# A one-core encoder step with a mixture of experts: x of the next expert split by whole banks, its norm weights multiplied in ahead of the scatter, and four passages in another order

## The chip, the core and the metric

The kernel runs on one core of a Trainium2 chip. The metric is the device time of one execution in microseconds (us). Five engines work in parallel and wait for each other by semaphores: TensorE (PE in the profile; PEld is its loading of weights), VectorE (DVE), ScalarE (ACT), GpSimd (POOL) and SyncE (SP). Matmul results go to PSUM, eight banks P0 to P7 of 512 f32 columns each; everything else lies in SBUF.

## The reference

Two streams, 256 prompt rows and 32 sample rows (288 together), of width 1024, go through a pooling layer with a dense SwiGLU, then through an attention layer, and last through a mixture of eight experts, two for each row. The part that matters here:

```python
def moe_swiglu(x, w_router, w_gu, w_down):
    logits = (x @ w_router).astype(jnp.float32)
    top_v, top_i = lax.top_k(logits, TOP_K)
    top_w = jax.nn.softmax(top_v, axis=-1)
    gates = jnp.sum(jax.nn.one_hot(top_i, N_EXPERTS, dtype=jnp.float32) * top_w[..., None], axis=-2)
    out = jnp.zeros(x.shape, jnp.float32)
    for e in range(N_EXPERTS):
        out = out + gates[..., e:e + 1] * swiglu(x, w_gu[e], w_down[e]).astype(jnp.float32)
    return out.astype(x.dtype)
...
            h = h + o @ w_o[i]
        u = rms_norm(h, g_ffn_norm[layer])
```

`x` of `moe_swiglu` is `u`: each row over its root mean square, times the norm weights `g_ffn_norm[1]`. Each expert has weights of 1024 x 5632 and 2816 x 1024.

## The kernel before

**Pieces.** The weights of an expert come as 33 pieces of 128x2048 f32 (1 MB each) through a ring of 11 places, loaded on SP's queue. Matmuls are wanted near f32's precision: every operand is split into a high and a low part of type fp32r, and `products` makes three products (high x high, low x high, high x low). `high(n)` on ACT writes the high part of piece n (`w_hi`, line 1439); `low(n)` on DVE writes the low part, the piece minus `w_hi` (`w_lo`, line 1974). Each part has three buffers (`AHEAD = 3`), so `high(n + 3)` waits until TensorE has finished piece n (semaphore `a_used`), and `low` waits for `high`. A piece is 12 matmuls 512 wide, or 24 that are 256 wide in the first unit. The order of an expert, as pieces: 0 gate 0, 1 up 0 (the narrow unit), 2 and 3 gate 1, 4 and 5 up 1, 6 down 0, and so on to 25 and 26 gate 5, 27 and 28 up 5, 29 and 30 down 4, 31 and 32 down 5. Behind an up unit, `product` on DVE multiplies gate and up, TensorE turns the result (`turn`), ACT and DVE split it (`hidden_high`, `hidden_low`: `hTh`, `hTl`), and the down pieces take it. An expert has at most 128 rows (a slot of `CAP`); further passes for fuller experts are in the code and not taken here.

**x of an expert.** GpSimd scatters the normed rows (`urows`) into DRAM by expert (line 600), two scatters for each of three row tiles, and loads one expert's rows (line 605) once the previous expert's are turned. Behind piece 18, `x_turn` on TensorE transposes the next expert's rows into P4 and P5 (eight chunks of 128 columns, line 1098). The high part `xh` and the low part `xl` of x have one buffer each, so they are written at the end of the expert, behind piece 28, the last that reads x: `rows_high` on ACT (line 1446) and `rows_low` on DVE (line 1982), eight operations of 128x128 each, since every chunk is multiplied by its own column of the norm weights (`g_ffn`).

**What sets the order.** Each engine's instructions stand in the order of its program, written out by hand; an engine waits at the head of its queue until the semaphore is there. The loop over experts is a loop in the instruction stream of every engine, seven rounds and the last expert unrolled. Ahead of it stands the attention's end (lines 1008 to 1023 on TensorE: transposes of scores, `s_turn`, and of keys, `keys_out`, then `out_products`, the products with `w_o`), and the router, whose small operations on DVE compute the rows' places (lines 2033 to 2047). At the very end, expert 7's result is not scattered: `y7_hi` and `y7_lo` (lines 1508 and 2054) split it, three matmuls bring it back to the rows, and DVE adds it to `htok` (line 2061), stored by SP (lines 486 and 488).

Of the kernel before, what the change touches and what calls it, by code (L numbers as in the profile page):

```python
# [10 lines left out]
D = 1024  # L11
# [50 lines left out]
assert NPIECE % RING == 0 and NPIECE % AHEAD == 0  # L62
SUM_AT = {10: 0, 13: 1, 16: 2, 26: 3, 28: 4, 30: 5}
# [6 lines left out]
def build_program(nc, ins, outs):  # L70
# [9 lines left out]
    with ctx:  # L80
# [62 lines left out]
        wf = sb("wf", [128, KC, H]); wr = sb("wr", [128, KC, NE])  # L143
        rms = sb("rms", [128, 2, TOK]); rstd = sb("rstd", [128, 2, TOK])
        negs = sb("negs", [128, PAST + NS]); negp = sb("negp", [128, NP])
# [112 lines left out]
        A_USED, SILU, HM, HTH, HTL, Y_ST = 3, 2, 2, 1, 1, 16  # L258
# [115 lines left out]
        def _(sp):  # L374
# [106 lines left out]
            for half in range(2):  # L481
                for t in range(3):
                    sp.wait_ge(S("y_done"), 3 * half + t + 1)
                    cols = slice(512 * half, 512 * half + 512)
                    if t < 2:
                        sp.dma_start(outs["y_prompt"][0, 128 * t:128 * t + 128, cols], htok[:, t, cols]).then_inc(S("y_out"), 16)
                    else:
                        sp.dma_start(outs["y_sample"][0, :, cols], htok[0:NS, 2, cols]).then_inc(S("y_out"), 16)
# [4 lines left out]
        def _(pool):  # L493
# [95 lines left out]
            pool.wait_ge(S("pvs_mm"), 4)  # L589
            pool.iota(slots_row, [[1, CAP]], base=0, channel_multiplier=0, allow_small_or_imprecise_dtypes=True)\  # L590
# [19 lines left out]

            def gather(n):
# [9 lines left out]
            pool.wait_ge(S("y_rows"), 16 * NE + Y_ST)  # L621
# [8 lines left out]
            for p in range(1, PASSES):  # L630
                with pool.If(n > p * CAP):
# [5 lines left out]
                    with pool.Fori(0, NE - 1) as e:  # L637
                        next_rows(e, e + p * NE, p)
                    pool.wait_ge(S("e_x"), 2 * NE * (p + 1))
                    pool.wait_ge(S("y_rows"), 16 * (NE * (p + 1) + y_before(p + 1)) + Y_ST)  # L640
# [8 lines left out]
        def _(pe):  # L649
# [12 lines left out]
            pe.wait_ge(S("const"), IDENT)  # L662
            for t in range(2):
# [344 lines left out]
            for j in range(4):  # L1008
                s_turn(j)
                if j < 2:  # L1010
                    keys_out(2 * j)
                    s_scores(j + 2)
                    s_values(j)
                    keys_out(2 * j + 1)
                elif j == 2:
                    s_values(2)
                else:
                    keys_out(4)
                    keys_out(5)
                    pe.wait_ge(S("wo_lo"), 1)  # L1020
                    pe.wait_ge(S("ps_exp"), 4)
                    out_products(0, range(KC - 2))
                    s_values(3)
# [22 lines left out]
            for d in range(KC):  # L1046
# [4 lines left out]
                m = out_products(d, range(KC) if d else range(KC - 2, KC))  # L1051
# [49 lines left out]
            def expert(it, p, last):  # L1101

                def matmuls(n):
# [29 lines left out]

                for n, (kind, u, q) in enumerate(PIECES):
                    if (kind, u, q) == ("gate", 0, 0):
                        pe.wait_ge(S("e_xl"), it * 2 + 2)
# [8 lines left out]
                    matmuls(n)  # L1145
# [34 lines left out]
        def _(act):  # L1180
# [212 lines left out]
            s_exp(2)  # L1393
            keys(1)
            s_copy(1)
            keys(2)
            o_high(0)
            s_exp(3)
            keys(3)
            s_copy(2)  # L1400
            o_high(1)
            wo_high(1)
            s_copy(3)
            keys(4)
            o_high(2)
            keys(5)
            o_high(3)
# [711 lines left out]
```

## Time and profile before

| | us |
|---|---|
| median of three runs | 1243.63 |
| lowest and highest | 1241.02, 1243.81 |
| the profiled execution | 1243.15 |
| its span, from the first to the last instruction | 1241.5 |
| busy: TensorE, DVE, ACT, GpSimd | 1198.6, 960.7, 786.1, 67.0 |
| span 384.0 to 420.5 (the attention's end) | 36.5, of which TensorE busy 30.0 |
| span 463.0 to 1229.0 (the eight experts) | 766.0, of which TensorE busy 753.7 |

The page of the profile gives, for each group of instructions, the time that its engine was busy and the time that the engine stood idle directly ahead of it, with the engine and line that ended the idle time. A timeline lists single instructions, with the same remark in brackets. A view by windows gives each engine's busy time in a stretch, and the clock that TensorE was granted there, as a share of 2.4 GHz.

### The profile page before, as it was taken

Reading aid. Unit: us, or ns where it says so; the run is one execution under the profiler, and the core shown is the slowest. Engines: PE = TensorE matmul, PEld = TensorE weight load, DVE = VectorE, ACT = ScalarE, POOL = GpSimd, SP = SyncE. Lnnn points to the kernel's source line nnn. Section 1 sums busy time; section 2 is a strip of 40 time slices with the busy share of each in tenths; the row PEclk is TensorE's granted clock in tenths of the full one; section 3 lists DMA queues with packets and bytes.
Section 4 is the critical chain, followed back from the end, with each engine's and each line's share of the span. In section 5 each row is a group of like instructions: output and inputs, shape, how many; then the busy total and the mean of one; then the engine's idle time right before and its main releaser. Section 6 shows DMA issues by size and latency. Waiting matters only on the chain.

```text
span 1241.5 us, 18169 instructions
## 1 busy us (share of the span) xinstructions
PE 1198.6 (97%) x6807; PEld 1040.7 (84%) x6809; DVE 960.7 (77%) x954; ACT 786.1 (63%) x809; POOL 67.0 (5%) x114
## 2 busy tenths in 40 slices
PE   7999999999998889999999999999999999999996
PEld 6999999988976877878878888888888888888884
DVE  7765566665755448898898888888888888888996
ACT  5533355643265258777777777777777777777772
POOL 3050200000000003000000000000000000001010
PEclk9999999999999999999999999999999999999999
DMA  9879993342332709999999999999999999999971
GB/s 295 267 255 410 405 358 136 104 168 79 126 108 102 241 35 374 395 385 384 381 385 366 379 379 359 373 381 368 386 381 357 388 379 357 387 363 353 397 267 42
DMA packets 175929, 374.19 MB, mean 301 GB/s; under 512 B 6529, under 2 KB 46529, under 8 KB 175870
## 3 DMA queue, kind: packets, MB, share of 16 engines
q1 hardware_dynamic: 165086, 335.89, 74.5%
q0 software_dynamic: 9536, 33.31, 6.9%
q10 hardware_dynamic: 1248, 4.22, 0.8%
q8 instruction: 36, 0.59, 0.2%
q14 instruction: 23, 0.19, 0.0%
HBM read 341.14 MB, written 32.25 MB: 301 GB/s over the span
## 4 chain that ended last, share of the span: by engine, by line
PE 86%; DVE 6%; ACT 3%; issue 3%; DMA 1%; SPq 0%; DVEq 0%; ACTq 0%
PE P L651 82%; ACT w_hi L1439 2%; DMA ring<-in_w_ffn_gu 1%; PE P L1131 1%; DVE w_lo L1974 1%; DVE xl L1982 1%; PE P L1098 0%; DVE hTl L2003 0%; PE P L903 0%; DVE hT L1998 0%; ACT w_hi L1375 0%; DVE ring L1623 0%; PE P L971 0%; DVE regD L2061 0%; PE P L843 0%
## 5 line engine op out<-in xcount | busy, mean ns | idle before, releaser
L1974 DVE TENSOR_TENSOR w_lo<-ring,w_hi 128x2048 fp32r<-128x2048 f32 x264 | 603.6, 2290 | 88.6 <-ACT w_hi L1439 87.8
L1439 ACT ACTIVATE w_hi<-ring 128x2048 fp32r<-128x2048 f32 x264 | 506.2, 1922 | 186.4 <-PE P L651 181.7
L651 PE MATMUL P<-w_hi,xh 128*128 128x512 f32 (+1 forms) x768 | 291.1, 379 | 4.6 <-DVE xl L1982 2.8
L651 PE MATMUL P<-w_hi,xl 128*128 128x512 f32 (+1 forms) x768 | 286.7, 373 | 0.0
L651 PE MATMUL P<-w_lo,xh 128*128 128x512 f32 (+1 forms) x768 | 286.4, 373 | 0.0
L651 PE MATMUL P<-uh,w_hi 128*128 128x288 f32 x720 | 214.8, 298 | 1.1 <-DVE ul L1613 0.7
L651 PE MATMUL P<-uh,w_lo 128*128 128x288 f32 x656 | 193.2, 294 | 0.0
L651 PE MATMUL P<-ul,w_hi 128*128 128x288 f32 x592 | 174.5, 295 | 0.0
L651 PEld LDWEIGHTS P<-w_hi,xh 128*128 128x128 f32 x768 | 145.5, 189 | 29.4 <-issue 3.0
L651 PEld LDWEIGHTS P<-w_hi,xl 128*128 128x128 f32 x768 | 145.4, 189 | 25.7
L651 PEld LDWEIGHTS P<-w_lo,xh 128*128 128x128 f32 x768 | 145.7, 190 | 23.7
L651 PE MATMUL P<-w_hi,hTh 128*128 128x512 f32 x352 | 138.7, 394 | 9.4 <-DVE hTl L2003 9.4
L651 PEld LDWEIGHTS P<-uh,w_hi 128*128 128x128 f32 x720 | 135.7, 189 | 3.5 <-issue 1.9
L651 PE MATMUL P<-w_hi,hTl 128*128 128x512 f32 x352 | 137.2, 390 | 0.0
L651 PE MATMUL P<-w_lo,hTh 128*128 128x512 f32 x352 | 137.1, 389 | 0.0
L651 PEld LDWEIGHTS P<-uh,w_lo 128*128 128x128 f32 x656 | 123.3, 188 | 0.0
L651 PEld LDWEIGHTS P<-ul,w_hi 128*128 128x128 f32 x592 | 111.1, 188 | 0.2
L651 PEld LDWEIGHTS P<-w_hi,hTh 128*128 128x128 f32 x352 | 66.1, 188 | 26.1 <-issue 11.6
L651 PEld LDWEIGHTS P<-w_hi,hTl 128*128 128x128 f32 x352 | 66.1, 188 | 14.0
L651 PEld LDWEIGHTS P<-w_lo,hTh 128*128 128x128 f32 x352 | 66.1, 188 | 13.3
L1588 DVE TENSOR_TENSOR w_lo<-ring,w_hi 128x2048 fp32r<-128x2048 f32 x21 | 48.1, 2292 | 25.6 <-ACT w_hi L1219 25.6
L1268 ACT ACTIVATE regE<-regE 128x288 f32<-128x288 f32 x22 | 9.8, 445 | 80.1 <-DVE regE L1690 80.1
(335 smaller groups left out, 1225.9 us busy)
## 6 DMA issues: line engine op xcount, KB each, us to landing
ring<-in_w_moe_gu SPq DMA_DIRECT2D x176, 1024.0 KB, 7.4
ring<-in_w_moe_down SPq DMA_DIRECT2D x88, 1024.0 KB, 7.3
ring<-in_w_ffn_gu SPq DMA_DIRECT2D x22, 1024.0 KB, 13.6
x_rows<-QS POOLq DMA_DIRECT2D x23, 512.0 KB, 12.7
ring<-in_w_ffn_down SPq DMA_DIRECT2D x4, 2816.0 KB, 31.7
y_rows<-QS POOLq DMA_DIRECT2D x19, 512.0 KB, 23.4
ring<-in_w_kvf SPq DMA_DIRECT2D x4, 2048.0 KB, 8.7
ring<-in_w_q SPq DMA_DIRECT2D x2, 2048.0 KB, 10.6
```

The costliest lines, as they stand in the source:

```text
L651: return pe.matmul(out, lhsT, rhs, start=start, stop=stop, **kw)
L1131: m = pe.transpose(P[2][:, 128 * f:128 * f + 128], hm[:, 128 * f:128 * f + 128], ident[:, :])
L1268: act.activation(sg[:, f % 2, :], sg[:, f % 2, :], ACT.Silu).then_inc(S("ffn_sg"), 1)
L1439: act.activation(w_hi[:, n % AHEAD, :], piece(n), ACT.Copy).then_inc(S("a_hi"), 1)
L1588: dve.tensor_tensor(ffn_part(w_lo, f), ffn_raw(f), ffn_part(w_hi, f).bitcast(F32), ALU.subtract)\
L1974: dve.tensor_tensor(w_lo[:, n % AHEAD, :], piece(n), w_hi[:, n % AHEAD, :].bitcast(F32), ALU.subtract)\
L1982: m = dve.scalar_tensor_tensor(xl[:, c, :], P[4 + half][:, CAP * (c % 4):CAP * (c % 4) + CAP], g_ffn[:, 1, c:c + 1], xh[:, c, :].bitcast(F ...
```

## The change

1. **By banks.** The norm weights are multiplied into the rows before the scatter: `scatter_rows` on DVE replaces ACT's scaling of `urows`, with the weights as a row `g_moe` broadcast by a load on GpSimd's queue. So `rows_high` and `rows_low` need no weights and become one operation of 128x512 for each half. On ACT they stand behind pieces 27 and 28. On DVE the first half stands behind `product(5)`, and the second at the end of the expert, behind the last `low`. TensorE waits for the first half ahead of piece 0 and for the second at its chunk 4.
2. **The first expert** keeps the old form for its own x, is written out ahead of the loop on ACT and DVE, and takes up the three `scatter_rows` and the small operations of the router (`destinations`, `places`, `gates`). ACT loads its tables ahead of x's split. ACT's copies of y stand behind `high`, half by half, and the store of y goes to GpSimd's queue.
3. **The attention's end** is in another order on TensorE, ACT and DVE.
4. **The end.** The last two pieces run half by half (`ending`), and ACT issues the stores of the sample.
5. Fourteen transposes of the identity stand at the start of TensorE's program.

```diff
+URO = {3: 0, 5: 1, 7: 2}
...
@@ -479,13 +483,10 @@
             for half in range(2):
-                for t in range(3):
+                for t in range(2):
                     sp.wait_ge(S("y_done"), 3 * half + t + 1)
...
@@ -587,6 +588,7 @@
             pool.wait_ge(S("pvs_mm"), 4)
+            pool.dma_start(g_moe[:, :], ins["g_ffn_norm"][1:2].to_broadcast([128, D])).then_inc(S("g_row"), 16)
...
             with pool.Fori(0, NE - 1) as e:
                 next_rows(e, e, 0)
+                store_rows(e, e, 0)
+            store_rows(NE - 1, NE - 1, 0)
...
@@ -660,6 +672,8 @@
             pe.wait_ge(S("const"), IDENT)
+            for _ in range(14):
+                pe.transpose(P[7][:, 0:128], ident[:, :], ident[:, :])
...
@@ -1005,22 +1019,28 @@
+            s_turn(2)
+            keys_out(2)
+            pe.wait_ge(S("wo_lo"), 1)
+            pe.wait_ge(S("ps_exp"), 3)
+            out_products(0, range(0, 2))
+            s_values(2)
+            s_turn(3)
+            keys_out(3)
+            out_products(0, range(2, 4))
+            s_values(3)
+            keys_out(4)
+            out_products(0, range(4, 6))
+            keys_out(5)
+            out_products(1, range(0, 6))
...
@@ -1119,6 +1139,8 @@
                             c = ks * q + j
+                            if (kind, u, c) == ("gate", 0, 4):
+                                pe.wait_ge(S("e_xl"), it * 2 + 2)
...
+                def ending():
+
+                    n = last_of("down", 5)
+                    piece_split(pe, it, n)
+                    for half in range(2):
+                        for f in range(4):
+                            hi, lo_ = w_hi[:, (n - 1 + f // 2) % AHEAD, :], w_lo[:, (n - 1 + f // 2) % AHEAD, :]
+                            at = 1024 * (f % 2) + 512 * half
+                            m = products(P[(3, 6)[half]][:, :],
+                                         three(hTh[:, 1, f, :], hTl[:, 1, f, :], hi[:, at:at + 512], lo_[:, at:at + 512]),
+                                         False, f == 3)
...
                     if (kind, u, q) == ("gate", 0, 0):
-                        pe.wait_ge(S("e_xl"), it * 2 + 2)
+                        pe.wait_ge(S("e_xl"), it * 2 + 1)
...
+            def rows_high(num, halves=(0, 1)):
+                for half in halves:
                     act.wait_ge(S("e_x"), num * 2 + (half + 1))
-                    for c in range(4 * half, 4 * half + 4):
-                        m = act.activation(xh[:, c, :], P[4 + half][:, CAP * (c % 4):CAP * (c % 4) + CAP], ACT.Copy,
-                                           scale=g_ffn[:, 1, c:c + 1])
-                    m.then_inc(S("e_xh"), 1)
...
+                    act.activation(xh[:, 4 * half:4 * half + 4, :].rearrange("p c n -> p (c n)"), P[4 + half][:, :], ACT.Copy)\
+                        .then_inc(S("e_xh"), 1)
...
-                    if n == last_of("up", 5) and not last:
+                    if (kind, u) == ("up", 5) and not last:
                         piece_used(act, it, n)
-                        rows_high(it + 1)
+                        rows_high(it + 1, (q,))
...
             high(0, 1)
-            rows_high(0)
+            act.wait_ge(S("routed"), TOP2)
+            act.activation(tv[:, 4, :], tv[:, 3, :], ACT.Exp).then_inc(S("router_act"), 1)
+            act.activation(silu_scratch[:, :], one[:, :], ACT.Silu)
+            first_rows_high(0)
             high(0, 2)
...
-            for t in range(3):
-                r = 128 if t < 2 else NS
-                act.activation(urows[0:r, t, :], htok[0:r, t, :], ACT.Copy, scale=rs_tok[0:r, t:t + 1])\
-                    .then_inc(S("urows"), 1)
...
+            def rows_low(num, halves=(0, 1)):
+                for half in halves:
                     dve.wait_ge(S("e_xh"), num * 2 + (half + 1))
...
+                    dve.tensor_tensor(xl[:, 4 * half:4 * half + 4, :].rearrange("p c n -> p (c n)"), P[4 + half][:, :],
+                                      xh[:, 4 * half:4 * half + 4, :].rearrange("p c n -> p (c n)").bitcast(F32), ALU.subtract)\
+                        .then_inc(S("e_xl"), 1)
...
+            def scatter_rows(t):
+
+                r = 128 if t < 2 else NS
+                dve.wait_ge(S("g_row"), 48)
+                dve.scalar_tensor_tensor(urows[0:r, t, :], htok[0:r, t, :], rs_tok[0:r, t:t + 1], g_moe[0:r, :],
+                                         ALU.mult, ALU.mult).then_inc(S("urows"), 1)
...
                     if n == last_of("up", u) and kind == "up":
                         product(u)
+                        if u == 5 and not last:
+                            rows_low(it + 1, (0,))
                     if n + AHEAD < NPIECE:
                         low(it, n + AHEAD)
                     elif not last:
                         low(it + 1, n + AHEAD - NPIECE)
                     if kind == "gate" and n == last_of("gate", u) and u:
                         hidden_low(u - 1)
-                    if n == last_of("up", 5) and not last:
-                        rows_low(it + 1)
+                    if n == last_of("down", 5) and not last:
+                        rows_low(it + 1, (1,))
+                    if opening and n in URO:
+                        scatter_rows(URO[n])
+                    if opening and n == 4:
+                        destinations()
+                    if opening and n == 6:
+                        places()
+                    if opening and n == 8:
+                        gates()
```

On DVE, at the end of an expert of the loop, the order before is this (`hT` is written by `product(5)`, the `w_lo` is piece 31's, `P` stands for a PSUM bank, `gains` for the norm weights):

```order
L1998 TENSOR_TENSOR hT<-hT,P 128x512 [waits a_used]
L1974 TENSOR_TENSOR w_lo<-ring,w_hi 128x2048 [waits a_hi]
L1980 ISA
L1982 SCALAR_TENSOR_TENSOR xl<-P,gains,xh 128x128 [waits e_xh]
L1982 SCALAR_TENSOR_TENSOR xl<-P,gains,xh 128x128 x3
L1980 REGISTER_ALU
L1982 SCALAR_TENSOR_TENSOR xl<-P,gains,xh 128x128 [waits e_xh]
L1982 SCALAR_TENSOR_TENSOR xl<-P,gains,xh 128x128 x3
L2003 TENSOR_TENSOR hTl<-P,hTh 128x512 [waits e_hth]
```

All eight `xl` stand between the `w_lo` of piece 31 and `hTl`. In the changed kernel the same place on DVE begins so:

```order
L2083 TENSOR_TENSOR hT<-hT,P 128x512 [waits a_used]
L2038 ISA
L2039 TENSOR_TENSOR xl<-P,xh 128x512 [waits e_xh]
L2026 TENSOR_TENSOR w_lo<-ring,w_hi 128x2048 [waits a_hi]
L2088 TENSOR_TENSOR hTl<-P,hTh 128x512 [waits e_hth]
```

Behind `hTl` come the `w_lo` of piece 32 and of the next expert's pieces 0, 1 and 2, and the round of the loop on DVE ends with the last two of these, the second half of x, and the branch:

```order
L2025 REGISTER_ALU
L2026 TENSOR_TENSOR w_lo<-ring,w_hi 128x2048 [waits a_hi]
L2025 REGISTER_ALU
L2026 TENSOR_TENSOR w_lo<-ring,w_hi 128x2048 [waits a_hi]
L2038 REGISTER_ALU
L2039 TENSOR_TENSOR xl<-P,xh 128x512 [waits e_xh]
L2130 REGISTER_ALU
L2130 COMPARE_AND_BRANCH
```

One `xl` moved ahead of piece 31's `w_lo`, the other behind the `w_lo` of the next expert's piece 2. On TensorE, piece 0 of an expert (the first matmuls of the loop's round) begins like this before:

```order
L1138 ISA [waits e_xl]
L245 ISA [waits e_silu]
L651 MATMUL P<-w_hi,xh 128x256 [waits a_lo]
L651 MATMUL P<-w_lo,xh 128x256
L651 MATMUL P<-w_hi,xl 128x256
```

In the changed kernel TensorE has, behind the same beginning and twelve matmuls, a second wait at chunk 4:

```order
L663 MATMUL P<-w_hi,xh 128x256
L663 MATMUL P<-w_lo,xh 128x256
L663 MATMUL P<-w_hi,xl 128x256
L1143 REGISTER_ALU
L663 MATMUL P<-w_hi,xh 128x256 [waits e_xl]
```

The wait for all of `xl` moved from the head of the piece to its middle.

## Rows read from the trace of the kernel before

**Rows 1.** The page: TensorE's busy time; one group's busy, mean, idle before it.

```profile
PE 1198.6 (97%) x6807; PEld 1040.7 (84%) x6809; DVE 960.7 (77%) x954; ACT 786.1 (63%) x809; POOL 67.0 (5%) x114
...
L651 PE MATMUL P<-w_hi,hTh 128*128 128x512 f32 x352 | 138.7, 394 | 9.4 <-DVE hTl L2003 9.4
```

**Rows 2.** TensorE's timeline, one passage: start us, us, instruction, idle before and releaser.

```profile
651.58 0.49 PE L651 MATMUL P<-w_hi,hTh 128*128 128x512 f32 x1 [1.25 <-DVE hTl L2003]
...
658.60 0.28 PE L651 MATMUL P<-w_hi,xh 128*128 128x256 f32 x1
```

**Rows 3.** DVE's timeline at the same passage.

```profile
646.50 2.28 DVE L1974 TENSOR_TENSOR w_lo<-ring,w_hi 128x2048 fp32r<-128x2048 f32 x1
648.70 2.15 DVE L1982 SCALAR_TENSOR_TENSOR xl<-P,gains,xh 128x128 fp32r<-128x128 f32 x8
650.77 0.68 DVE L2003 TENSOR_TENSOR hTl<-P,hTh 128x512 fp32r<-128x512 f32 x1
...
659.31 2.29 DVE L1974 TENSOR_TENSOR w_lo<-ring,w_hi 128x2048 fp32r<-128x2048 f32 x1 [0.42 <-ACT w_hi L1439]
```

**Rows 4.** ACT's timeline at the same passage.

```profile
657.37 1.92 ACT L1439 ACTIVATE w_hi<-ring 128x2048 fp32r<-128x2048 f32 x1 [0.80 <-PE P L651]
```

**Rows 5.** Windows: length, busy PE, PEld, DVE, ACT, POOL, clock, DMA share, GB/s.

```profile
402.90:409.70 6.80, 6.12 (x28) 5.27 (x27) 3.35 (x4) 2.62 (x5) 1.56 (x3) 0.51 0.26 98
414.50:418.00 3.50, 3.45 (x26) 3.45 (x27) 2.41 (x3) 1.01 (x1) 0.00 (x0) 1.00 1.00 385
460.20:463.00 2.80, 0.00 (x0) 0.01 (x1) 2.76 (x10) 2.78 (x6) 0.00 (x0) 1.00 0.00 0
464.40:467.80 3.40, 3.40 (x18) 3.40 (x18) 3.30 (x6) 3.39 (x4) 0.00 (x0) 0.53 0.47 137
```

**Rows 6.** TensorE's timeline at the attention's end, the instructions with idle time before them.

```profile
393.29 0.66 PE L971 MATMUL P<-ident,regC 128*128 128x128 f32 x4 [1.81 <-ACT regD L1360]
...
400.41 1.10 PE L651 MATMUL P<-ring 128*128 128x64 f32 x8 [0.86 <-ACT ring L1386]
...
405.46 1.04 PE L971 MATMUL P<-ident,regC 128*32 128x128 f32 x4 [0.68 <-ACT regE L1360]
...
414.55 0.40 PE L651 MATMUL P<-oTh,w_hi 128*128 128x288 f32 x1 [2.06 <-DVE uh L1896]
...
419.60 0.40 PE L651 MATMUL P<-causal,ones 128*128 128x24 f32 x2 [0.79 <-DVE hT L1930]
```

**Rows 7.** TensorE's timeline: first expert's piece 3, turn of x, last piece pair.

```profile
475.02 0.50 PE L651 MATMUL P<-w_hi,xh 128*128 128x512 f32 x1 [1.77 <-DVE w_lo L1974]
...
519.95 1.03 PE L1098 MATMUL P<-ident,regE 128*128 128x128 f32 x8
...
1222.64 0.51 PE L651 MATMUL P<-w_hi,hTh 128*128 128x512 f32 x1 [0.71 <-DVE hTl L2003]
```

**Rows 8.** DVE's timeline in the first expert and at the last piece pair.

```profile
467.08 0.18 DVE L2033 TENSOR_TENSOR QS<-QS,slot_base 128x24 f32<-128x24 f32 x1
...
491.22 2.29 DVE L1974 TENSOR_TENSOR w_lo<-ring,w_hi 128x2048 fp32r<-128x2048 f32 x1 [0.42 <-ACT w_hi L1439]
...
1222.51 2.28 DVE L1974 TENSOR_TENSOR w_lo<-ring,w_hi 128x2048 fp32r<-128x2048 f32 x1
1224.70 1.27 DVE L1989 SCALAR_TENSOR_TENSOR regD<-ring,QS,regD 32x1024 f32<-32x1024 f32 x1
```

**Rows 9.** GpSimd's timeline: first and fourth of six scatters, load of x.

```profile
469.29 1.06 POOL L600 DMA_INDIRECT x_rows<-regE,dest_i  x1 [56.48 <-ACT regE L1501]
...
473.19 2.60 POOL L600 DMA_INDIRECT x_rows<-regE,dest_i  x1 [0.30 <-issue]
...
485.82 0.57 POOL L605 DMA_DIRECT2D regE<-x_rows  x1 [5.39 <-DMA x_rows<-regE,dest_i]
```

**Rows 10.** The seven loads of x (line 605), from issue to landing.

```profile
DMA to landing us min/median/max: 5.4/6.6/8.8
```

**Rows 11.** SyncE's timeline at the end: start us, us, instruction.

```profile
1232.53 2.16 SPq L488 DMA_DIRECT2D out_y_sample<-regD  x1
```

More of the change, by code:

```diff
@@ L1006, in out_products @@
                 return m
[L1008 to L1023, printed above, removed]
+            s_turn(0)
+            keys_out(0)
+            s_scores(2)
+            s_values(0)
+            s_turn(1)
+            keys_out(1)
+            s_scores(3)
+            s_values(1)
+            s_turn(2)
[12 more added lines that the diff above has]
+            out_products(1, range(0, 6))
             def logits(k):
@@ L1144, in expert @@
                             pe.wait_ge(S("e_y"), it * 2 + 2 * (1 + y_before(p)))
-                    matmuls(n)
+                    if last and (kind, u) == ("down", 5):
+                        if q == 0:
+                            ending()
+                    else:
+                        matmuls(n)
                     if n == last_of("gate", u) and kind == "gate" and u >= 1:
@@ L1393, in _ @@
             s_exp(2)
+            s_copy(1)
             keys(1)
-            s_copy(1)
-            keys(2)
             o_high(0)
             s_exp(3)
-            keys(3)
             s_copy(2)
+            keys(2)
             o_high(1)
@@ L1403, in _ @@
             s_copy(3)
+            o_high(2)
+            keys(3)
             keys(4)
-            o_high(2)
+            o_high(3)
             keys(5)
-            o_high(3)
             wo_high(2)
@@ L1520, in _ @@
                     expert(NE - 1, NE - 1 + p * NE, p, True)
-                    y_copies(NE, NE * (p + 1), p)
+                    for half in range(2):
+                        y_copy(NE * (p + 1), p, half)
+                    act.wait_ge(S("pass_done"), p)
+            for half in range(2):
+                act.wait_ge(S("y_done"), 3 * half + 3)
+                cols = slice(512 * half, 512 * half + 512)
+                act.dma_start(outs["y_sample"][0, :, cols], htok[0:NS, 2, cols]).then_inc(S("y_out"), 16)
         @block.vector
@@ L1899, in _ @@
             s_norm(1)
-            wo_low(0)
             s_negmax(2)
             s_out(0)
+            s_norm(2)
+            wo_low(0)
+            s_negmax(3)
             o_low(0)
-            s_norm(2)
-            s_negmax(3)
             s_out(1)
             s_norm(3)
-            o_low(1)
-            wo_low(1)
-            s_out(2)
-            o_low(2)
-            s_out(3)
-            o_low(3)
-            wo_low(2)
             then(dve.memset(tv[:, 1, :], 1.0))
@@ L1918, in _ @@
             m.then_inc(S("wrg_ready"), 1)
+            o_low(1)
+            s_out(2)
+            wo_low(1)
+            o_low(2)
+            s_out(3)
+            o_low(3)
             def add_squares(c):
@@ L1932, in _ @@
                     add_squares(d - 1)
-                if d == 1:
-                    wo_low(3)
+                if d in (1, 3):
+                    wo_low(2 if d == 1 else 3)
             add_squares(KC - 1)
```

131 lines of the change are left out of this document (76 added, 55 removed).

## The prediction

> **What bounds the kernel now.** I read the page first. The profiled execution took 1243.15 us and its span is 1241.5 us (the table above), so 1.65 us lie around the span; the median of the three runs, 1243.63 us, is 0.48 us above it, and I make the sum against 1243.15. TensorE is busy for 97% of the span [rows 1], so almost everything that the change can give or cost is found in TensorE's idle time and in stretches at a lower clock. The same group shows where the largest repeated idle of the expert loop is: the matmuls on `hTh` of `products` stood idle for 9.4 us behind DVE's `hTl`. Next I read TensorE's timeline across the end of one expert: there the first matmul of piece 31, at 651.58, had 1.25 us of idle ahead of it, and there are seven such passages, so 9.4 / 7 = 1.34 us each. Some 6 us later the next expert's piece 0 runs, with 24 matmuls 256 wide; the thirteenth, the first on the second half of x, starts at 658.60 [rows 2].
>
> DVE's timeline beside it tells why TensorE waited: the eight `xl` operations (2.15 us together) stand ahead of `hTl`, so that this starts at 650.77, and TensorE starts 0.81 us after that. The last row of the group is the other thing to remember: the `w_lo` of the next expert's piece 2 starts at 659.31 and takes 2.29 us [rows 3]. It cannot start earlier, because its `w_hi` on ACT starts at 657.37 and takes 1.92 us [rows 4], and that write waits until TensorE has left piece 32 in the same buffer.
>
> **The split of x by banks.** Half 0 of `xl` becomes one operation of 128x512 behind `product(5)`. The nearest operation of the trace is `hTl`, a subtraction of the same size with a bank as its source: 0.68 us. Neighbours on DVE overlap by 0.08 (a `w_lo` of 2.28 us from 646.50 is followed at 648.70), so the step to the next operation is 0.60. From the first of the eight `xl` to `hTl` it was 2.07 us; it becomes 0.60, and `hTl` comes 1.47 us earlier where 1.34 were missing [rows 3]. That stall goes: 9.4 us gained over the seven passages.
>
> Half 1 is what I think decides. In the new order it stands behind the `w_lo` of the next expert's piece 2, and TensorE asks for it ahead of the thirteenth matmul of piece 0. On the times of before: the `w_lo` begins at 659.31, `xl` follows 2.20 us behind it (the spacing of such a pair, 646.50 to 648.70), and TensorE starts 0.81 us after `xl` does, as it did with `hTl`: 659.31 + 2.20 + 0.81 = 662.32, where it stood at 658.60 before [rows 2, 3]. This is 3.72 us. An earlier TensorE helps nothing, because the chain (piece 32 left, `w_hi`, `w_lo`, `xl`) hangs on TensorE itself. What is queued behind the waiting matmul is the rest of piece 0, and behind that `w_hi` of piece 3, which waits for piece 0's buffer; pieces 1 and 2 are ready by then, so nothing further is late. Seven passages cost 7 x 3.72 = 26.0 us, and with the 9.4 us gained the net is **+16.6 us**. Bounds of the wait: 3.12 us if `xl` of one bank cost nothing, 4.16 if it cost what four of the eight cost (1.04); the net is then +12.4 to +19.7, and I hold to the price of `hTl`, whose form is the same. On ACT the two operations 128x512 take the place of eight, which only shortens ACT's work. Nothing hangs on the copies of y that now stand behind `w_hi` 3 and 4 (TensorE asks for them at piece 6), nor on the store of y on GpSimd's queue behind the load of x, since the next expert's copy is the first to need it: 0.
>
> **The clock behind the new wait.** The windows of the trace show TensorE's granted clock. Behind its idle 460.20 to 463.00, 2.80 us long, the stretch 464.40 to 467.80 was granted 0.53 on average, the lower level of 1.2 GHz against 2.4 GHz, for nearly all of its 3.4 us: about 1.6 us lost. The stretch 402.90 to 409.70, behind shorter idle spells, was granted 0.51. The stretch 414.50 to 418.00 directly behind an idle of 2.06 us was granted 1.00 [rows 5]. So an idle spell need not lower the clock, and one of 2.80 did. The new spell, 3.72 us, is longer than any of these. Bounds are 0 and 7 x 1.6 = 11.2; I take 1.4 each, **+9.8 us**, near the upper end, since the nearest row in length is the one with the loss. ACT and DVE catch up while TensorE is slow, which cannot pull the next expert's start ahead.
>
> **The attention's end in another order.** Five idle spells stand on TensorE in this stretch: 1.81, 0.86, 0.68, 2.06 and 0.79 us, 6.20 in all [rows 6]. The first waits for a key's copy on ACT, the second for the exponentials, the fourth for DVE's `o_low`. The new order puts matmuls that are ready in each of the first four places (transposes of scores and keys one block later, output products two chunks at a time), and DVE's `wo_low` and `o_low` come nearer to when they are asked for. The fifth, for `hT` in the first step of the output loop, stays, since that loop's first result comes no earlier relative to the products. So 5.4 us go. The new waits there are those of the first output products for `wo_low` and `o_low`, with the transposes of block 3 queued behind them; I price them at nothing, since TensorE reaches these products only behind the scores and values of block 3 and the transposes of block 2, and leave a loss of 2 us for the range. The stretch at 0.51 of 6.8 us [rows 5] cost 6.8 x 0.49 = 3.3 us; with its idle spells filled I count that as recovered: **-8.7 us**. The bounds are -3.4 (the lower clock stays, and those 2 us) and -9.5 (the fifth goes too).
>
> **The router and the first expert.** ACT's scaling of the rows (three operations) leaves the place ahead of `w_hi` 3, so the idle of 1.77 us ahead of piece 3 can go [rows 7]. But DVE takes the three scalings up, and 16 small operations move from ahead of the first expert into it. A multiplication 128x1024 isn't in the trace at this place; DVE's `add_rows`, with the same three operands, took 1.27 us, so three make 3.8 us, and the small operations of 0.18 us each, 16 of them, at least 2.9 us more. DVE's idle was 0.42 us at a piece (the row of 491.22 in [rows 8]). Bounds: -1.8 with all of it hidden, +5.0 with 6.7 less four pieces' 0.42 on the path. I take **-1.4 us**, since the operations are spread over six pieces whose `w_lo` run ahead of TensorE.
>
> The scatter starts later, and this has a deadline. Its rows are complete behind `w_lo` of piece 10: 491.22 + 2.29 + 1.28 - 1.77 = 493.0. In the trace a scatter took 1.06 us while DVE did nothing long and 2.60 us when a `w_lo` ran beside it [rows 9]. With six at about 2.2 and 0.3 between, that is 15 us; then the wait of 5.39 ahead of the load, and the load, 6.6 us to landing in the median of seven [rows 10]: 493.0 + 15.0 + 5.4 + 6.6 = 520.0. TensorE turns these rows at 519.95, or 518.2 when everything is 1.77 earlier [rows 7]. I take **+1.8 us**, between 0 (short scatters, and 5.4 to landing) and 6.4 (rival C).
>
> What the trace shows of the scatter has a rule beside it. The Trainium skill (SBUF — State Buffer, section Who interferes with whom) says that a VectorE instruction with two SBUF inputs contends with a GpSimd instruction that reads SBUF. The trace agrees: 1.06 us without, 2.60 us with the `w_lo`, which has two such inputs. By that rule all six scatters would be of the long kind, which is rival C below.
>
> **The end.** The last piece pair is done half by half, and so must wait for the `w_lo` of piece 32, which ends at 1222.51 + 2.28 = 1224.8; TensorE began at 1222.64 [rows 7, 8]: +2.2 us. Behind it, the copy and split of half 0 run beside 12 matmuls: up to the 1.27 us that a DVE operation of 1024 columns takes here, of which I take 0.9. The stores of the sample leave SP for ACT; SP's slowest issue, 2.16 us, was one of them [rows 11], and I take half of that, 1.0 us. **+0.3 us**, between -1.5 and +2.5. The transposes added at the start run while TensorE waits for x: 0.
>
> **The sum.** 1243.15 + 16.6 + 9.8 - 8.7 - 1.4 + 1.8 + 0.3 = 1261.55, so 1261.6 us.
>
> **The rivals.** A is this forecast; its own range is 1253 to 1270, from the bounds of the terms, which do not all fall on one side.
> B: the same wait, but the clock holds, as it did behind the spell of 2.06 us. That takes the 9.8 away: 1251.8 us. For it: behind the spell of 2.06 us the full clock stayed [rows 5, 6]; against it: the new one is longer than all of them, and behind the one of 2.80 us the clock fell.
> C: the wait and the lowered clock as in A, and every scatter takes 2.60 us. Then 493.0 + 6 x 2.90 + 5.39 + 8.8 = 524.6, and TensorE stands 6.4 us for x of expert 1 where A has 1.8: 1266.2 us. For it: DVE runs `w_lo` for 2.29 of some 2.7 us of each piece; against it: three scatters of the trace, which met gaps, were short.
> D, the other side: `xl` of half 1 is ready in time and the changes at the passages only gain. It decides at the thirteenth matmul of piece 0: `w_lo` of piece 2 would have to end over 3.7 us earlier, that is, to be released ahead of piece 32's end. Then 1243.15 - 9.4 - 8.7 - 1.4 + 1.8 + 0.3 = 1225.8 us. The order of the instructions on DVE and the buffer that piece 2 shares with piece 32 speak against it.
>
> **How the numbers follow.** A 0.65, B 0.15, C 0.12, D 0.08. The prediction is A's 1261.6 us. The range 1247 to 1270 holds A, most of B and most of C, and leaves out D. A measurement of this kernel can tell about 0.3% from no change, 3.7 us. Faster by more than that: D, 0.08. Within it: the lower tail of B, where attention gives its full 9.5 and no bound but the lower one of the wait is met, 0.04. Slower: the rest, 0.88.
>
> **What would show it.** In the changed kernel's trace TensorE should stand 3.5 to 4 us at the thirteenth matmul of each later expert's piece 0, released by DVE's `xl`, and no longer at piece 31. Windows of 3 to 4 us behind it should show a clock near 0.5 in most passages. The attention stretch should be about 9 us shorter, the idle ahead of piece 3 gone, and TensorE's turn of x of expert 1 should wait for a load for 0 to 3 us. The prediction is wrong if that wait at the thirteenth matmul isn't there: then the order on DVE, or what releases `w_hi` of piece 2, is not what I read.

## The result: 1263.13 us, and where the 19 us came in

The changed kernel takes 1263.13 us (median of four runs, 1262.39 to 1263.56) against 1243.53 us for the kernel before, a ratio of 1.0159 with a 95% interval of 1.0145 to 1.0174. The prediction was 1261.6 us, with a range of 1247 to 1270. The span of the profiled execution grew from 1241.5 to 1260.3 us, by 18.8 us. Read along TensorE's timeline, from landmark to landmark, the two traces differ like this (the end of the span is read to 0.1 us):

| stretch, by what TensorE starts | before, us | after, us | difference |
|---|---|---|---|
| start of the program to the beginning of the attention's end | 384.25 | 383.99 | -0.26 |
| from there to the router's logits | 35.60 | 25.47 | -10.13 |
| logits to piece 0 of expert 0 | 43.15 | 40.11 | -3.04 |
| from there to the turn of x of expert 1 | 56.95 | 60.29 | +3.34 |
| from there to the last `turn`, with seven passages | 698.58 | 725.14 | +26.56 |
| last `turn` to the matmuls that bring y back to the rows | 10.58 | 13.54 | +2.96 |
| from there to the end of the span | 12.39 | 11.76 | -0.63 |

On the page of the changed kernel TensorE's share of busy time fell only from 97% to 96%, but the group with the largest idle is another one. These are the span, the first row of busy times, and two groups (busy, mean ns of one, then idle before and its releaser):

```profile
span 1260.3 us, 18066 instructions
...
PE 1208.2 (96%) x6823; PEld 1049.8 (83%) x6823; DVE 960.2 (76%) x915; ACT 777.1 (62%) x764; POOL 75.9 (6%) x123
...
L663 PE MATMUL P<-w_hi,xh 128*128 128x512 f32 (+1 forms) x768 | 296.5, 386 | 26.3 <-DVE xl L2039 24.6
...
L663 PE MATMUL P<-w_hi,hTh 128*128 128x512 f32 x352 | 139.1, 395 | 4.6 <-DVE w_lo L2026 3.5
```

The 9.4 us of [rows 1] behind `hTl` are gone, and 24.6 us behind `xl` have come. TensorE's busy time itself rose by 9.6 us, with no more work than the 14 transposes at the start: most of that is the lower clock. The passage into the third expert shows both; first TensorE's timeline (start us, us, instruction, idle before and releaser), to be held against [rows 2]:

```profile
650.83 0.28 PE L663 MATMUL P<-w_hi,xl 128*128 128x256 f32 x1
654.61 0.39 PE L663 MATMUL P<-w_hi,xh 128*128 128x256 f32 x1 [3.50 <-DVE xl L2039]
...
656.13 0.41 PE L663 MATMUL P<-w_hi,xl 128*128 128x256 f32 x1
656.34 0.41 PE L663 MATMUL P<-w_hi,xh 128*128 128x256 f32 x1
```

Twelve matmuls of piece 0 run, the last at 650.83; the thirteenth starts 3.78 us later where 0.12 is the spacing. Behind it the matmuls start 0.21 us apart, not 0.12. DVE at the same passage, against [rows 3]:

```profile
640.32 0.68 DVE L2039 TENSOR_TENSOR xl<-P,xh 128x512 fp32r<-128x512 f32 x1
640.92 2.28 DVE L2026 TENSOR_TENSOR w_lo<-ring,w_hi 128x2048 fp32r<-128x2048 f32 x1
643.12 0.68 DVE L2088 TENSOR_TENSOR hTl<-P,hTh 128x512 fp32r<-128x512 f32 x1
...
651.66 2.29 DVE L2026 TENSOR_TENSOR w_lo<-ring,w_hi 128x2048 fp32r<-128x2048 f32 x1 [0.42 <-ACT w_hi L1481]
653.87 0.68 DVE L2039 TENSOR_TENSOR xl<-P,xh 128x512 fp32r<-128x512 f32 x1
```

The first half of `xl` costs 0.60 us ahead of `w_lo` where eight operations cost 2.07, so `hTl` is in time. The second half starts only at 653.87, behind the `w_lo` of the next expert's piece 2. ACT's row says why that is late: its `w_hi` waits for TensorE to leave piece 32 (compare [rows 4]).

```profile
649.71 1.92 ACT L1481 ACTIVATE w_hi<-ring 128x2048 fp32r<-128x2048 f32 x1 [0.80 <-PE P L663]
```

Windows of 3.60 us behind the thirteenth matmul, at the second and the seventh passage (busy PE, PEld, DVE, ACT, POOL, then the granted clock); the other five read the same, 0.56 each:

```profile
654.61:658.21 3.60, 3.60 (x18) 3.60 (x19) 0.00 (x0) 0.99 (x1) 0.00 (x0) 0.56 0.97 348
```

```profile
1149.54:1153.14 3.60, 3.60 (x18) 3.60 (x19) 0.00 (x0) 0.93 (x1) 0.00 (x0) 0.56 1.02 386
```

So a passage loses 3.66 us to the wait and 3.60 x 0.44 = 1.58 us to the lower level of the clock (1.2 instead of 2.4 GHz), and gains the stall of before. That stall cost 1.47 us: from one turn of x to the next there are 95.21 us before and 93.74 in the first experiment below, where neither wait is left. 3.66 + 1.58 - 1.47 = 3.77 us, and the trace has 98.99 against 95.21, 3.78 more.

### The profile page after: what moved, and what is told of

Read it like the earlier page. It is cut to its first block, busy times and chain, and to the rows that moved or that the text cites. A ratio compares the mean times of both kernels' runs of the same rounds, so it can differ in the third digit from the quotient of the medians.

```text
span 1260.3 us, 18066 instructions
## 1 busy us (share of the span) xinstructions
PE 1208.2 (96%) x6823; PEld 1049.8 (83%) x6823; DVE 960.2 (76%) x915; ACT 777.1 (62%) x764; POOL 75.9 (6%) x123
## 4 chain that ended last, share of the span: by engine, by line
PE 85%; DVE 6%; ACT 3%; DMA 2%; issue 2%; POOL 1%; SPq 0%; DVEq 0%; POOLq 0%; ACTq 0%
PE P L663 82%; DVE w_lo L2026 2%; ACT w_hi L1481 2%; PE P L1153 1%; DMA ring<-in_w_ffn_gu 1%; POOL x_rows L602 1%; DMA regE<-x_rows 1%; DMA x_rows<-regE,dest_i 1%; PE P L1118 1%; PE P L917 0%; DVE regD L2046 0%; DVE xl L2039 0%; DVE regE L2074 0%; DVE ring L1676 0%; DVE regD L2143 0%
## 5 line engine op out<-in xcount | busy, mean ns | idle before, releaser
L663 PE MATMUL P<-w_hi,xh 128*128 128x512 f32 (+1 forms) x768 | 296.5, 386 | 26.3 <-DVE xl L2039 24.6
L663 PE MATMUL P<-w_hi,xl 128*128 128x512 f32 (+1 forms) x768 | 290.8, 379 | 0.0
L663 PE MATMUL P<-w_lo,xh 128*128 128x512 f32 (+1 forms) x768 | 290.3, 378 | 0.0
L663 PEld LDWEIGHTS P<-w_hi,xh 128*128 128x128 f32 x768 | 149.8, 195 | 53.4 <-DVE xl L2039 26.0
L663 PEld LDWEIGHTS P<-w_hi,xl 128*128 128x128 f32 x768 | 149.4, 195 | 25.7
L663 PEld LDWEIGHTS P<-w_lo,xh 128*128 128x128 f32 x768 | 150.3, 196 | 23.4
```

What stands on the lines that cost most here:

```text
L663: return pe.matmul(out, lhsT, rhs, start=start, stop=stop, **kw)
```

## The experiments

Each ratio is to the kernel before on the same chip, whose median there was 1241.55 us (first four runs), 1241.92 (next four) and 1242.54 (last three).

**The second half of `xl` at another place.** One condition on DVE, from the changed kernel:

```diff
-                    if n == last_of("down", 5) and not last:
+                    if n == last_of("down", 4) and not last:
                         rows_low(it + 1, (1,))
```

> The changed kernel with one line moved: the second half of xl stands behind the w_lo of the next expert's piece 0 instead of piece 2's, all else as it is. My theory: the wait at the thirteenth matmul (idle 3.50 us, some 3.65 lost) and the stretch at half clock behind it (3.60 us at 0.56, 1.58 lost) both go, 7 x 5.23 = 36.6 us: 1263.1 - 36.6 = 1226.5 us, with no idle of TensorE over 0.3 us at a passage. Rival 1, the lowered clock belongs to the passage and not to the wait: 7 x 3.65 = 25.6 goes, 1237.5 us. Rival 2, the moved operation makes w_lo of piece 1 or 2 late by its own 0.60 us: 4 us of new waits, 1230.7 us.

Measured: 1227.97 us, ratio 0.9891 (0.9874 to 0.9908). From one turn of x to the next there are now 93.74 us, where the changed kernel has 98.99: 5.25 us per passage, 5.23 were expected. Over a whole period TensorE has no idle left and the clock stays at 1.00 (a window from 700.50 to 794.20):

```profile
700.50:794.20 93.70, 93.70 (x452) 78.46 (x451) 82.91 (x48) 70.66 (x49) 1.06 (x2) 1.00 1.03 382
```

Both rivals fall: the clock's loss went with the wait, and the 0.60 us on DVE made nothing late. By the period the passages with the split by banks are thus a gain (93.74 us against 95.21 before), and the place of the second half on DVE made the kernel slower.

**The wait without the idle.** In the changed kernel, ahead of the wait at chunk 4:

```diff
                             if (kind, u, c) == ("gate", 0, 4):
+                                for _ in range(26):
+                                    pe.transpose(P[7][:, 0:128], ident[:, :], ident[:, :])
                                 pe.wait_ge(S("e_xl"), it * 2 + 2)
```

> The changed kernel, with 26 transposes of the identity into the unused bank P7 put ahead of the wait at chunk 4 of piece 0, so that TensorE has work in the 3.5 us in which it waits (their result is used by nothing). My theory: the wait stays, the clock stays at 1.00 behind it, and 7 x 1.58 = 11 us come back: 1252 us, up to 1254 if the transposes outlast the wait a little. Rival, the fall of the clock has nothing to do with TensorE standing idle: 1263 us or a little more, the windows behind the wait still at 0.56.

Measured: 1253.62 us, ratio 1.0105 (1.0089 to 1.0122), 9.5 us under the changed kernel by the medians, which come from two chips, and 6.7 us by the two ratios. The wait stays (the thirteenth matmul starts 3.79 us after the twelfth, as before); the transposes fill it but for 0.66 us. Windows of the wait and of the 3.60 us behind it:

```profile
651.40:655.05 3.65, 2.99 (x28) 2.75 (x27) 3.17 (x3) 0.67 (x1) 0.00 (x0) 1.00 1.01 408
655.05:658.65 3.60, 3.60 (x30) 3.60 (x31) 0.00 (x0) 1.86 (x2) 0.00 (x0) 1.00 1.02 383
```

The clock is 1.00 where it was 0.56, and 30 matmuls run where there were 18. The rival falls: the lower clock came from TensorE's idle. The seven passages of the changed kernel are one case repeated (the clock falls 0.43 to 0.45 us behind each thirteenth matmul), but the lower clock was there in all its runs: the mean clock over the span was 0.983 to 0.986 in each of the four, and 0.994 or 0.995 in each of the four here. The period of 97.50 us against 98.99 gives the price, 1.49 us per passage.

**The attention's end alone.** The kernel before with the new order of that stretch on the three engines, of which TensorE's part is shown in the change's diff:

> The kernel before, with the new order of the attention's end alone (TensorE, ACT and DVE). My theory from the two traces: 10.0 us less between the start of that stretch and the logits, nothing given back later: 1243.5 - 10.0 = 1233.5 us. By the prediction's own price of 8.7: 1234.8. Rival, the time is given back at the router, which waits for something that does not move: 1238 to 1243 us.

Measured: 1232.28 us, ratio 0.9934 (0.9917 to 0.9951), 9.3 us less than before, and 10.1 us in the trace between the same landmarks (35.60 to 25.49). Nothing was given back at the router. The stretch as a window, in this kernel:

```profile
384.00:410.00 26.00, 26.00 (x204) 23.39 (x203) 16.42 (x42) 17.18 (x33) 1.82 (x4) 1.00 0.56 188
```

TensorE has no idle there and a clock of 1.00; [rows 5] had 0.51 in a part of it.

**The last two pieces in their old order**, on top of the first experiment's kernel, with the sample's stores left on ACT (left out below: ACT's copy of the first half waits for the last piece again):

```diff
-                    if last and (kind, u) == ("down", 5):
-                        if q == 0:
-                            ending()
-                    else:
-                        matmuls(n)
+                    matmuls(n)
```

> The kernel of the run with the second half early, with the last two pieces in their old order (piece by piece, both halves) and the stores of the sample still issued by ACT. My theory: the half-by-half order costs the wait for w_lo of piece 32 (2.99 us idle against 0.71) and gives back less than that at the end; without it the time is 2 to 3 us under the other run: 1223.5 to 1224.5 us. Rival, the overlap of the first half's copy and split pays for the wait: within 1 us of the other run.

Measured: 1224.51 us, ratio 0.9863 (0.9843 to 0.9882); 3.5 us under the first experiment's kernel by the medians, and by the traces 2.1 us from the last `turn` to the end of the span (25.27 and 23.19). The rival falls. Whether the clock made the half-by-half order so dear was tried with TensorE kept busy ahead of the wait, in the first experiment's kernel:

```diff
                     n = last_of("down", 5)
+                    for _ in range(22):
+                        pe.transpose(P[7][:, 0:128], ident[:, :], ident[:, :])
                     piece_split(pe, it, n)
```

> The kernel with the second half early (half-by-half order of the last two pieces kept), with 22 transposes of the identity into the unused bank P7 ahead of the wait of 2.98 us for w_lo of piece 32, so that TensorE has work there. My theory: the half-by-half order costs two things, the wait (2.3 us more than the old order's 0.7) and a clock of 0.53 for 3.5 us behind it; the transposes leave the wait and take the second away: 1.5 us under the kernel with the second half early, 1226.5 us where that had 1228.0, with windows at 1.00 behind the wait. Rival, the clock falls at the end whatever TensorE did: no difference, windows still near 0.53.

Measured: 1225.53 us, ratio 0.9863 (0.9847 to 0.9880), where the first experiment's kernel had 0.9891; the intervals overlap, so the traces must tell. In the first experiment's kernel the 3.5 us behind the wait look like this:

```profile
1208.60:1212.10 3.50, 3.50 (x10) 2.67 (x10) 0.07 (x1) 0.00 (x0) 0.00 (x0) 0.53 0.02 5
```

and with the transposes like this:

```profile
1208.60:1212.10 3.50, 3.50 (x17) 2.90 (x16) 0.69 (x1) 0.60 (x1) 0.00 (x0) 1.00 0.00 0
```

From the first matmul of the pair to those that bring y back there are 7.17 us in the first (1207.63 to 1214.80) and 5.56 in the second: 1.61 us were the clock's. That the transposes kept it up is not shown. The kernel that was busy while waiting, and the last one of this section, have the same order at the end, an idle of 2.99 and 3.00 us and no transposes there, and their windows read:

```profile
1233.90:1237.40 3.50, 3.50 (x17) 2.90 (x16) 0.74 (x2) 0.60 (x1) 0.00 (x0) 1.00 0.00 0
1210.20:1213.70 3.50, 3.50 (x17) 2.88 (x16) 0.76 (x2) 0.60 (x1) 0.00 (x0) 1.00 0.00 0
```

The pair took 5.53 us in both. So behind the same wait the clock fell in two traces (the changed kernel's and the first experiment's) and held in two. From the last `turn` to the matmuls that bring y back there are 10.55 us in the old order, 11.93 half by half where the clock held, and 13.57 where it fell. Against the old order's 6.47 us for the pair the overlap of the halves gains 0.91, which is less than the wait costs.

**The opening.** Four kernels on the same chip: the one with the old last pieces again, as a measure; `places` and `gates` behind pieces 18 and 22 (from 6 and 8); the three scalings behind pieces 2, 3 and 4 (`URO = {2: 0, 3: 1, 4: 2}`); and both.

> The kernel of the run with the old last pieces once more, on the chip of the three runs beside it, as their measure: 1224.5 us, give or take the 2 us by which chips differ.

> The same, with places and gates of the router behind pieces 18 and 22 of the first expert instead of 6 and 8 (10 small operations, 2.1 us of DVE). My theory: until x of expert 1 is turned two things bind, DVE's queue (TensorE's waits of 0.94, 1.05 and 0.54 us) and the chain of scalings, scatters and load (1.88 us). The chain starts only 0.85 us earlier (places stood ahead of the third scaling), so the waits for w_lo shrink and the wait for the load grows, and the sum falls by 0.9 us only: 1223.6 us. Rival, the waits are independent: 2.1 us less, 1222.4 us.

> The same as the first, with the three scalings behind pieces 2, 3 and 4 instead of 3, 5 and 7. My theory: the scatters start some 9 us earlier and the wait for the load of x (1.88 us) goes; DVE's work is the same, so its waits stay near 2.5 us in sum: 1.9 us less than the first run, 1222.6 us. Rival, the scalings come while DVE is furthest behind and cost TensorE their 2.4 us there: no gain, 1224 to 1225 us.

> Both moves of the two runs before this. My theory: with the load of x out of the way the 2.1 us of small operations count in full: 1.9 + 2.1 = 4.0 us less than the first run, 1220.5 us. Rival, only one of the two gains shows: 1222.5 us.

Measured: 1224.47 us (ratio 0.9867, 0.9851 to 0.9883); 1234.07 (0.9941, 0.9928 to 0.9955); 1221.90 (0.9842, 0.9829 to 0.9855); and 1222.41 (0.9848, 0.9835 to 0.9861). The earlier scalings did what was expected by trace: no wait for x is left, and of the three waits for DVE the last two are replaced by one of 2.09 us. Both moves together are no better than that within the intervals, and 1222.41 is next to the rival's 1222.5; the intervals of both overlap that of the first kernel too. In the traces the stretch from piece 0 to the turn of x of expert 1 took 60.38 us in the first kernel, 59.25 with the earlier scalings and 57.37 with both moves. The last two differ mainly in the clock, which fell behind an idle of 2.09 us in one and held behind 2.13 us in the other:

```profile
478.60:482.00 3.40, 3.40 (x10) 2.62 (x9) 3.26 (x6) 0.00 (x0) 2.85 (x2) 0.50 0.87 222
476.60:480.00 3.40, 3.40 (x18) 2.77 (x18) 3.35 (x2) 1.24 (x1) 2.92 (x2) 1.00 0.86 221
```

The second kernel was expected at 1223.6, or 1222.4 by the rival, and both were wrong by 10 us. TensorE's row for the turn of x and GpSimd's rows in that kernel:

```profile
517.23 1.97 PE L1118 MATMUL P<-ident,regE 128*128 128x128 f32 x8 [10.72 <-DMA regE<-x_rows]
```

```profile
481.36 8.44 POOL L602 DMA_INDIRECT x_rows<-regE,dest_i  x1 [72.26 <-DVE regE L2068]
490.10 2.09 POOL L602 DMA_INDIRECT x_rows<-regE,dest_i  x1 [0.30 <-issue]
...
509.43 0.58 POOL L607 DMA_DIRECT2D regE<-x_rows  x1 [6.00 <-DMA x_rows<-regE,dest_i]
```

One scatter lasted 8.44 us, so x came 8.9 us later than in the first of these kernels (an idle of 10.72 against 1.79), and the eight transposes took 1.97 us: the clock was 0.50 from 517.23 to 522.40. DVE's timeline beside it, where a row without a bracket had no idle before it:

```profile
480.99 2.27 DVE L2020 TENSOR_TENSOR w_lo<-ring,w_hi 128x2048 fp32r<-128x2048 f32 x1
483.19 0.67 DVE L2082 TENSOR_TENSOR hTl<-P,hTh 128x512 fp32r<-128x512 f32 x1
483.79 2.27 DVE L2020 TENSOR_TENSOR w_lo<-ring,w_hi 128x2048 fp32r<-128x2048 f32 x1
485.99 0.67 DVE L2077 TENSOR_TENSOR hT<-hT,P 128x512 f32<-128x512 f32 x1
486.59 2.27 DVE L2020 TENSOR_TENSOR w_lo<-ring,w_hi 128x2048 fp32r<-128x2048 f32 x1
489.04 2.29 DVE L2020 TENSOR_TENSOR w_lo<-ring,w_hi 128x2048 fp32r<-128x2048 f32 x1 [0.19 <-ACT w_hi L1477]
```

The scatter ended at 489.80, after DVE's first idle. To see whether `gates`, six short operations that had stood at 486 to 487 us in the first of these kernels, made the difference, they were put back, with `places` left behind piece 18:

> The kernel with the old last pieces, with places behind piece 18 and gates left behind piece 8. In the run with both moved away one scatter took 8.44 us and TensorE stood 10.72 us for x of expert 1. My theory: that scatter got through only where DVE stopped running long operations with two SBUF inputs, and the short gates are such a place: with them back the first scatter takes under 4 us, the wait for x is 1 to 3 us, and the time is within 2 us of the kernel with the old last pieces, 1223 to 1226 us. Rival, the gap of places ahead of the third scaling was the one that mattered, or the long scatter has another cause: a scatter over 6 us again, and 1230 us or more.

Measured: 1223.40 us, ratio 0.9853 (0.9836 to 0.9869). The first scatter and the turn of x:

```profile
481.29 2.83 POOL L602 DMA_INDIRECT x_rows<-regE,dest_i  x1 [72.43 <-DVE regE L2068]
```

```profile
509.26 1.09 PE L1118 MATMUL P<-ident,regE 128*128 128x128 f32 x8 [1.88 <-DMA regE<-x_rows]
```

The times come out as expected and the rival falls: with the short operations there, the same scatter at the same time takes 2.83 us. The theory behind it, that a scatter gets through only where DVE stops running long operations, does not hold, though. In the kernel with both moves a scatter began at 473.64 and ended at 476.47, in the middle of three `w_lo` in a row (473.26 to 479.95). The 13 traces have 78 of these scatters. Sixty-two began beside a `w_lo`, and 61 of them ended 0.73 to 0.94 us after the end of that `w_lo`, whatever DVE ran next; the 16 others took 0.86 to 1.06 us. The scatter of 8.44 us is the one exception: it passed over the ends of two `w_lo` (483.26 and 486.06) and ended 0.94 us after the third (488.86). Why it did stays open.

**The second half of `xl` ahead of `hTl`**, in place of the first experiment's position:

```diff
-                    if n == last_of("down", 4) and not last:
+                    if n == last_of("up", 5) and not last:
                         rows_low(it + 1, (1,))
```

> The kernel with the second half early, except that the second half of xl stands between w_lo of piece 31 and hTl, where all eight operations stood before the change. My theory: hTl starts 0.60 us later, and there are less than 0.1 us to spare, so TensorE waits 0.5 to 0.6 us for hTl at each of seven passages: 3.9 us over the kernel with the second half early, 1231.9 us where that had 1228.0. Rival, TensorE's queue has that much to spare: the same 1228 us, no wait for hTl.

Measured: 1229.76 us, ratio 0.9908 (0.9888 to 0.9927), which the first experiment's interval (0.9874 to 0.9908) does not tell apart. The trace does: the period is 94.33 us, 0.59 above 93.74, and TensorE waits at each of the seven passages as at this one:

```profile
640.27 0.49 PE L663 MATMUL P<-w_hi,hTh 128*128 128x512 f32 x1 [0.38 <-DVE hTl L2088]
```

So `hTl` had nothing to spare. The working left it 0.13 us (1.47 against 1.34), but by the periods the stall of before had cost all of the 1.47. Over seven passages the period makes 4.1 us.

## Why the prediction was right, step by step

**The passages.** Predicted +16.6 for the waits and +9.8 for the clock, 26.4 together; the trace has +26.56. The terms were a little further off than their sum: 7 x (3.66 - 1.47) = 15.3 us for the waits and 7 x 1.58 = 11.1 for the clock. The wait was priced at 3.72 us and lost 3.66; the price of `xl` by the row of `hTl` was met to the hundredth (0.68 us). The clock's 1.4 each was 1.58 in the windows and 1.49 by the experiment that kept TensorE busy. The stall of before was read too small. Of the 9.4 us of [rows 1], 0.71 belong to the last piece pair [rows 7], so a passage had 1.25 us of idle and not 1.34; and it cost 1.47, more than its idle. Rival B (the clock holds) fell with these windows, but the length of the wait alone did not make that sure, as the 3.00 us at the end of the last experiment's kernel show. Rival D fell with the order: the `w_lo` of piece 2 cannot be released ahead of piece 32's end.

**The attention.** Predicted -8.7 with bounds of -3.4 and -9.5, measured -10.13, beyond the bounds. The step that failed is that the fifth idle spell, 0.79 us for `hT`, would stay. It went, because most products of the loop's second step now stand ahead of it too and give DVE the time for the first addition. That makes -9.5. For the other 0.6 us no step is shown; five spells went, and a spell can cost more than its idle (1.47 us for 1.25 at a passage). The new waits for `wo_low` and `o_low`, priced at nothing, cost nothing.

**The opening.** Predicted -1.4 + 1.8 = +0.4, measured -3.04 + 3.34 = +0.30, but only the sum is right. The step did not look at the idle of 2.80 us ahead of piece 0, which the new order of `xh` and `xl` reduces to 0.65 at its chunk 4: that is most of the -3.04. Nor did it count that the lower clock behind the 2.80 us, 0.53 in [rows 5], would go with it: the first expert's first 36 matmuls, counted without the wait at chunk 4, took about 1.4 us less, which lies in the +3.34 and hides a part of the new waits. And it did not charge DVE's added work to TensorE. These are the waits in the first expert:

```profile
451.90 0.38 PE L663 MATMUL P<-w_hi,xh 128*128 128x256 f32 x1 [0.65 <-DVE xl L2032]
...
474.03 0.50 PE L663 MATMUL P<-w_hi,xh 128*128 128x512 f32 x1 [0.95 <-DVE w_lo L2026]
...
484.56 0.49 PE L663 MATMUL P<-w_hi,hTh 128*128 128x512 f32 x1 [1.05 <-DVE hTl L2088]
...
488.10 0.50 PE L663 MATMUL P<-w_hi,hTh 128*128 128x512 f32 x1 [0.52 <-DVE w_lo L2026]
...
509.86 1.09 PE L1118 MATMUL P<-ident,regE 128*128 128x128 f32 x8 [1.87 <-DMA regE<-x_rows]
```

The three for `w_lo` and `hTl` took 2.5 us where [rows 7] had one of 1.77. The last is the chain of scatters: 1.87 us where 1.8 were predicted. The six scatters took 2.83, 0.97, 2.53, 2.50, 1.81 and 2.10 us, 14.3 us with the pauses between, where 15 were assumed, so rival C, all of them long, did not come. The rule beside it holds in kind: the Trainium skill (SBUF — State Buffer, section Who interferes with whom) has VectorE operations with two SBUF inputs contend with GpSimd's reads of SBUF, and here the scatters that began without a `w_lo` beside them took 0.86 to 1.06 us, those that began beside one 1.80 to 2.84, and one 8.44. My own step fell short of it in the second opening experiment, which counted a chain started 0.85 us earlier and no contention at all.

**The end.** Predicted +0.3 with bounds of -1.5 and +2.5, measured +2.96 - 0.63 = +2.33: this is the worst term. The wait was priced right, at 2.2 (2.99 us idle against 0.71), and so was the overlap (0.9 and 0.91). Missing was the clock behind that wait, 1.6 us, though the same effect had been charged at the passages. It came in this trace and not in two others with the same wait (above), so that without it the term would have been about 0.7 us. The window:

```profile
1242.40:1245.90 3.50, 3.50 (x10) 2.73 (x10) 0.04 (x1) 0.00 (x0) 0.00 (x0) 0.55 0.02 5
```

The stores on ACT were taken at -1.0. From the matmuls that bring y back to the end of the span there are 12.39 us before, 11.76 after, and 11.99 and 12.64 in the two profiles of the kernel with the old last pieces, which has these stores: a gain is not shown.

**The start.** Predicted 0, measured -0.26 in the trace; this was not tried alone. The traces of the other kernels with these transposes have 382.81 to 385.49 us for this stretch, so a difference of 0.26 says nothing.

## What to carry to other kernels

When an operation is moved in an in-order queue, ask what the operation now ahead of it waits for: here a short subtraction was put behind one that is released by the very engine that needs the result, so an earlier start of that engine could not hide it. Price an idle spell on TensorE together with the clock of the stretch behind it, everywhere, and as a range: here nothing or 1.5 to 1.6 us. And before the size of a group's idle is divided by a number of places, list the places: one of them may be another passage.

## What the runs showed that I had not expected

The length of an idle spell on TensorE did not settle what the clock did behind it. It held behind 1.25 and 2.06 us. Ahead of the turn of x of expert 1 it fell behind 1.88 us in the kernel with 22 transposes at the end and held behind 1.88 us in the one with `gates` put back. It fell behind 2.09 and held behind 2.13, fell behind 2.98 and held behind 3.00 us. Behind 2.80 and behind the seven of 3.5 us it fell. Each of these falls lasted about 3.4 us; behind the spell of 10.72 the clock was low for another 5.2 us. Twenty-six plain transposes of the identity in each of the seven spells kept the clock at 1.00, worth 1.5 us each time.

At the router the clock was low for 10.2 us in four traces of the kernels with the new order, and the stretch from the logits to piece 0 took 41.4 to 42.0 us there; in the seven others it was low for 3.4 us, and the stretch took 40.1. That is near the 2 us by which executions of one kernel differ.

A scatter from SBUF by GpSimd that began beside a `w_lo` ended 0.73 to 0.94 us after that operation, 61 times in 62. Ten small operations of DVE, 2.1 us of work, moved to a later place, made the kernel 10 us slower, mainly by the one scatter that did not.

The lowest median of the kernels tried is that of the changed one with the second half of `xl` behind the `w_lo` of piece 0, the old order of the last pieces and the scalings behind pieces 2, 3 and 4: 1221.90 us, a ratio of 0.9842 (0.9829 to 0.9855) to the kernel before. The kernel with both moves of the opening (1222.41) is not told apart from it.
